# Casting five weight blocks straight into the weight ring and copying them to scratch afterwards

### What is the reference?

```python
h = rmsnorm(x, norm1_g)
xa, ga, q, k, v, gr, sa, sb = split(h @ w_in)
ya = gelu(ga) * rg_lru(causal_conv4(xa))
ret = chunkwise_retention(rope(q), rope(k) * 64 ** -0.5, v)
yb = silu(gr) * head_rmsnorm(ret)
m = sigmoid(sa) * (ya @ w_branch_a) + sigmoid(sb) * (yb @ w_branch_b)
x = x + m @ w_out
x = x + square(relu(rmsnorm(x, norm2_g) @ w_ff1)) @ w_ff2
out = rmsnorm(x, norm_f_g)
```

### Which lines change?

Blocks 5 to 9 (gr, sa, sb) get no cast to scratch of their own. In the first own tile GpSimd loads them with a cast straight into the slot, at set points of its program, and SyncE copies each from the slot to scratch. The other eight casts (10 to 13, 23, 25, 27, 29) are all issued in the prefix, 1, 2, 3 and 2 behind the four tiles, and the five that were issued in and behind the first own tile are gone. Behind prefix tile 3 GpSimd no longer waits for the x of tile 5. On SyncE the copies of four of the five first blocks move behind the rotary load of tile 4, and x of tile 5 behind the copy of gr. Slots that held blocks 5 to 9 wait for their copy before they are loaded again.

```diff
-PREFIX_CASTS = (0, 2, 3, 3)
+SOFT_FIRST = (5, 6, 7, 8, 9)
+PREFIX_CASTS = (1, 2, 3, 2)
...
-            name = ("l_s%d" if key[1] in SOFT else "l_w%d") % s
+            once = key[0] == NST and key[1] in SOFT_FIRST
+            soft = key[1] in SOFT or once
+            name = ("l_s%d" if soft else "l_w%d") % s
             w_uses[name] += 1
-            (w_soft if key[1] in SOFT else w_loads).append((key[1], s, in_slot[s], w_end[in_slot[s]]))
+            before = in_slot[s] if in_slot[s][0] == NST and in_slot[s][1] in FIRST + SOFT_FIRST else None
+            (w_soft if soft else w_loads).append((key[1], s, before, w_end[in_slot[s]]))
             w_place[key] = (s, name, 16 * w_uses[name])
+            if once:
+                w_keeps.append((key[1], s, 16 * w_uses[name], w_first[key]))
...
-    CAST_REST = [5, 6, 7, 8, 9, 10, 11, 12, 13, 23, 25, 27, 29]
+    CAST_REST = [10, 11, 12, 13, 23, 25, 27, 29]
...
-            for s in range(3):
-                keep(s)
+            keep(FIRST[0], 0, 16)
             sync.dma_start(out=cb, in_=cb_d).then_inc(sems["l_cb"], 16)
             load_x(4)
             load_rotary(3)
-            keep(3)
-            keep(4)
+            load_rotary(4)
+            for s in range(1, 5):
+                keep(FIRST[s], s, 16)
+            keeps = list(w_keeps)
+
+            def keep_upto(pos):
+                while keeps and keeps[0][3] <= pos:
+                    b, s, val, _pos = keeps.pop(0)
+                    keep(b, s, val)
+
+            keep_upto(w_keeps[0][3])
             load_x(5)
-            load_rotary(4)
+            load_rotary(5)
             for i, (b, s, before, (_pos, freed)) in enumerate(w_loads):
-                if i == 2:
-                    load_rotary(5)
+                keep_upto(_pos)
                 q.wait_ge(freed[0], freed[1])
-                if before[0] == NST and before[1] in FIRST:
+                if before:
                     q.wait_ge(f"l_c{before[1]}", 16)
...
-                q.wait_ge(*x_in(st + 2, 0))
-                q.wait_ge(*x_in(st + 2, 7))
+                ahead = min(st + 2, NST)
+                q.wait_ge(*x_in(ahead, 0))
+                q.wait_ge(*x_in(ahead, 7))
...
             def first_main(st):
                 for j in range(4):
                     gated_in(st - 1, j)
+                load_blocks(walk_pos["xa", st, 3])
...
-                cast(1)
                 decayed_k(st, 1)
                 rope("k", st, 3)
+                load_blocks(walk_pos["k", st, 3])
...
                 decayed_k(st, 2)
+                load_blocks(walk_pos["v", st, 3])
                 ret_gate(st, 0)
...
                 gated_in(st, 1)
+                load_blocks(walk_pos["ga", st, 3])
                 ret_gate(st, 3)
...
-                    if st == NST and j in (0, 4):
-                        cast(1)
...
-                    if st == NST and u in (4, 12):
-                        cast(1)
```

More of the change, by code:

```diff
@@ L538, in build_nc @@
     w_end = {}
+    w_first = {}
+    w_keeps = []
     for pos, (kind, st, i) in enumerate(walk):
@@ L543, in build_nc @@
                 w_order.append(key)
+                w_first[key] = pos
             w_end[key] = (pos, finished(kind, st, i))
@@ L631, in _, with keep @@
             load_x(3)
-            def keep(s):
-                q.wait_ge(f"l_s{s}", 16)
-                if s == 0:
+            def keep(b, s, val):
+                q.wait_ge(f"l_s{s}", val)
+                if b == FIRST[0]:
                     q.wait_ge("l_half", 16)
-                sync.dma_start(out=scr[FIRST[s]], in_=wring[:, s, :]).then_inc(sems[f"l_c{FIRST[s]}"], 16)
-            for s in range(3):
-                keep(s)
+                sync.dma_start(out=scr[b], in_=wring[:, s, :]).then_inc(sems[f"l_c{b}"], 16)
+            keep(FIRST[0], 0, 16)
             sync.dma_start(out=cb, in_=cb_d).then_inc(sems["l_cb"], 16)
```

### What does the profiler show before the change?

One profiled execution on the slowest core, in us unless ns is written; L12 is line 12 of the kernel. 1 busy time (PEld: TensorE's weight loads), 2 busy tenths in 40 slices (PEclk: granted clock), 3 DMA queues, 4 the chain that ended last, 5 costly groups with the idle time before them and its releaser, 6 DMA issues.

```text
span 1080.5 us, 16458 instructions; the slowest of 8 cores (1073.6 to 1080.5 us)
## 1 busy us (share of the span) xinstructions
PE 1009.7 (93%) x5185; PEld 469.0 (43%) x5185; DVE 518.8 (48%) x770; ACT 497.2 (46%) x797; POOL 470.7 (44%) x482
## 2 busy tenths in 40 slices
PE   4898897779999999999999999999999999999996
PEld 1343333334444445444444454444444544444455
DVE  2879997664656414235565143256461442430024
ACT  3888883485445524234455433334653323143211
POOL 1243235336438944206278633052696340446400
PEclk9999999899999999999999999999999999999998
DMA  8899989454969994576377736674668465598632
GB/s 177 244 232 185 195 153 127 94 200 117 187 132 158 168 210 114 170 264 207 84 152 156 166 109 186 225 212 128 129 142 181 106 184 181 145 160 172 151 89 78
DMA packets 25923, 174.77 MB, mean 162 GB/s; under 512 B 2896, under 2 KB 5072, under 8 KB 6992
## 3 DMA queue, kind: packets, MB, share of 16 engines
q0 software_dynamic: 8976, 73.93, 41.8%
q1 hardware_dynamic: 16000, 93.50, 26.0%
q10 hardware_dynamic: 864, 6.29, 1.4%
HBM read 229.28 MB, written 27.26 MB: 237 GB/s over the span
## 4 chain that ended last, share of the span: by engine, by line
PE 73%; DVE 7%; issue 6%; DMA 5%; ACT 5%; POOL 4%; DVEq 0%; ACTq 0%; POOLq 0%; SPq 0%
PE psF L864 19%; PE psF L851 16%; PE psP L710 11%; PE psP L732 8%; PE psF L833 5%; DMA sb_wring<-scr 3%; PE psF L710 3%; PE psX L825 3%; PE psY L825 2%; DVE sb_R L1455 2%; DMA sb_wring<-wblk 2%; ACT L914 1%; PE psP L843 1%; PE psS L700 1%; PE psF L843 1%
## 5 line engine op out<-in xcount | busy, mean ns | idle before, releaser
L851 PE MATMUL psF<-sb_h,sb_wring 128*128 128x512 bf16 x1024 | 231.9, 379 | 2.9 <-ACT sb_rl L1179 2.6
L864 PE MATMUL psF<-sb_hid,sb_wring 128*128 128x512 bf16 x928 | 209.6, 379 | 0.0
L1914 POOL TENSOR_TENSOR sb_hid<-sb_rl 128x512 bf16<-128x512 f32 x128 | 137.6, 1078 | 127.7 <-ACT sb_rl L1179 124.9
L710 PE MATMUL psP<-sb_h,sb_wring 128*128 128x512 bf16 x608 | 151.4, 388 | 13.3 <-DVE sb_h L1405 9.1
L851 PEld LDWEIGHTS psF<-sb_h,sb_wring 128*128 128x128 bf16 x1024 | 99.7, 98 | 125.5 <-issue 6.5
L732 PE MATMUL psP<-sb_wring,sb_h 128*128 128x512 bf16 x592 | 141.5, 382 | 11.6 <-DMA sb_wring<-scr 7.4
L1179 ACT ACTIVATE sb_rl<-psF 128x512 f32<-128x512 f32 x128 | 75.9, 596 | 141.3 <-PE psF L851 112.4
L864 PEld LDWEIGHTS psF<-sb_hid,sb_wring 128*128 128x128 bf16 x928 | 88.3, 98 | 98.6
L710 PEld LDWEIGHTS psP<-sb_h,sb_wring 128*128 128x128 bf16 x608 | 59.8, 99 | 94.2 <-issue 30.4
L732 PEld LDWEIGHTS psP<-sb_wring,sb_h 128*128 128x128 bf16 x592 | 57.3, 98 | 82.0 <-issue 17.0
L1405 DVE SCALAR_TENSOR_TENSOR sb_h<-sb_x,sb_ca,sb_rstd 128x512 bf16<-128x512 f32 x88 | 62.9, 768 | 24.8 <-ACT sb_rstd L983 24.8
(11 more groups left out here) (211 smaller groups left out, 1439.0 us busy)
## 6 DMA issues: line engine op xcount, KB each, us to landing
sb_wring<-scr SPq DMA_DIRECT2D x67, 1024.0 KB, 6.8
sb_wring<-wblk POOLq DMA_DIRECT2D x52, 1024.0 KB, 10.6
scr<-wblk POOLq DMA_DIRECT2D x13, 1024.0 KB, 17.9
sb_x<-xt SPq DMA_DIRECT2D x10, 1024.0 KB, 17.3
outT<-sb_x ACTq DMA_DIRECT2D x6, 1024.0 KB, 6.8
scr<-sb_wring SPq DMA_DIRECT2D x5, 1024.0 KB, 30.8
sb_x<-xt POOLq DMA_DIRECT2D x2, 1280.0 KB, 7.7
sb_x<-xt SPq DMA_DIRECT2D x4, 512.0 KB, 7.8
```

What stands on the lines that cost most here:

```text
L710: ins = pe.matmul(out, lhsT=w3[:, c, cols], rhs=h1(st)[:, c, :], start=(c == 0), stop=(c == 7))
L851: ins = pe.matmul(out, lhsT=w3[:, c, (u % 4) * 128:(u % 4 + 1) * 128], rhs=H[1][:, c, :], start=(c == 0), stop=(c == 7))
L864: ins = pe.matmul(out, lhsT=w3[:, f, :], rhs=hid[:, f, :], start=(f == 0), stop=(f == 31))
L1914: p.tensor_tensor(out=hid[:, u, :], in0=rl[u % 2], in1=rl[u % 2], op=ALU.mult).then_inc(sems["p_hid"], 1)
```

### How fast was the old version?

| what | value |
|---|---|
| median of 3 runs | 1082.3 us (1082.1 to 1083.32) |
| the profiled execution | 1082.27 us, span of its slowest core (core 3) 1080.5 us |
| spans of the eight cores | 1073.6 to 1080.5 us |
| PE busy | 1009.7 us, 93% of the span |
| DVE, ACT, POOL busy | 48%, 46%, 44% |
| chain that ended last | PE 73%, DVE 7%, issue 6%, DMA 5% |
| issues `sb_wring<-scr` on SyncE's queue | 67, median 6.8 us to landing |
| issues `sb_wring<-wblk` on GpSimd's queue | 52, median 10.6 us |
| issues `scr<-wblk` (casts) on GpSimd's queue | 13, median 17.9 us |
| issues `scr<-sb_wring` on SyncE's queue | 5, median 30.8 us |

### Did it help?

Run time went down by 1.1%.

The changed kernel takes 1070.45 us (median of 4, the kernel before 1082.2 us beside it): ratio 0.9893, 95% interval 0.9879 to 0.9907, 11.75 us less. The profiled execution took 1070.75 us; its slowest core (core 7) has a span of 1069.0 us, and the other cores 1063.3 to 1068.1 us. The ratios and intervals leave out executions in which one die ran at a lower clock (one of the four here), the medians count them, and where two of four were such, the times of the other two are given.

A forecast was written before the change was run, and what follows sets the result against it. The prediction took gr's transfer to bound the kernel: about 5 of 7.4 us of wait and up to 1.8 us of slow matmuls go, VectorE gives back 1 or 2 us; about minus 5 us, 1077.3 us, range 1072.5 to 1083.5 us.

The forecast's parts named there:

- what bounds the kernel there: Where the change acts, one transfer binds: gr's block, requested at 160.95 us, lands 31.12 us later, and TensorE waits 7.4 us.
- the landing: gr, as a cast load behind two casts on the same queue, lands at 178 to 190 us; TensorE needs it at 184.9 us.
- the casts at about 141 us: Without GpSimd's 15.94 us wait for x of tile 5, two casts instead of three are issued near 141 us.
- their end at 168 to 172 us: The three casts of 113.12 us and these two, at 10 to 12 us each, end near 168 to 172 us.
- the later loads of sa and sb have slack: The loads of weight blocks sa and sb, later than gr's, have slack; no size was given.
- about 5 of the 7.4 us: Of TensorE's 7.4 us wait for gr, about 5 us go on average.
- VectorE's chain, right behind, gives back 1 or 2 us: Right behind TensorE's wait for gr and the slow matmuls, VectorE's chain gives back 1 or 2 us of the gain.
- up to 1.8 us of slow matmuls: Behind the wait for gr, up to 1.8 us go from eight matmuls that took 3.57 us, against 1.74 us before it.
- The sum of about 5 us: All terms of the change together: about minus 5 us for the kernel, predicted at 1077.3 us.

### Why was the prediction wrong: the cause was named, its size was not?

**The main cause.** The kernel became 11.75 us faster (1082.2 to 1070.45 us) because the weight block gr now lands at 181.0 us, 2.5 us before TensorE wants it, and no longer at 192.1 us, 7.4 us after. gr lands in time because the casts that compete with it (GpSimd's transfers of other weight blocks into the DRAM scratch) were issued at 142.9 us and not at 157.2 us, GpSimd no longer waiting there for x of tile 5, the input of the second own tile. With that wait and the early load of x put back into the changed kernel, everything else left as it is, it took 1082.47 us, and gr landed at 191.3 us; with x loaded early but not waited for it took 1069.8 to 1070.1 us, and gr landed at 181.1 us. (x stood ahead of the rotary table in the one and behind it in the other; TensorE and VectorE waited for the table in neither.) Within the run with the wait put back, the four cores whose casts went out before 150 us waited 3.6 to 5.0 us for gr, the four whose casts went out after 155 us 8.0 to 9.3 us. So the wait is what counted, and neither the 2 MB of x nor the straight load: with gr loaded from scratch as before, but as the oldest transfer on its queue, the kernel took 1070.79 us. On the slowest core 7.4 us of the gain are this wait, 1.7 us the lower clock that followed it, and 2.6 us waits for VectorE, one of whose instructions was stretched by GpSimd's work behind the late casts. The forecast was a gain of about 5 us.

**Right: what bounds the kernel there, and the landing.** The prediction put the casts at about 141 us (142.9 us measured), their end at 168 to 172 us (the second was issued at 143.4 us and took 28.0 us, so 171.4 us), and gr's landing at 178 to 190 us (181.0 us). It also said that the later loads of sa and sb have slack; TensorE waits for none of them.

**Wrong: the term "about 5 of the 7.4 us" for TensorE's wait for gr.** gr was to land between 178 and 190 us and was needed at 184.9 us. At 178 us all 7.4 us are saved, at 190 us 2.3 us, and 5 us is the mean of the two; yet the middle of the range, 184 us, saves all of it as well. Nor did the landing spread over the range: gr's load took 17.9 to 19.1 us on all eight cores, and the wait went from all eight, where it had been 4.3 to 8.8 us. The term was 7.4 us.

**Wrong: "VectorE's chain, right behind, gives back 1 or 2 us".** The prediction took this off the gain. Behind gr nothing was given back (TensorE was 1.0 us quicker there), and ahead of gr, where the prediction had no term, 2.6 us of waits for VectorE went as well. In the kernel before, TensorE waited for VectorE's rotary results there:

```profile
169.90 1.89 PE L732 MATMUL psP<-sb_wring,sb_h 128*128 128x512 bf16 x8 [0.44 <-DVE sb_rt L1482]
174.35 1.89 PE L732 MATMUL psF<-sb_wring,sb_h 128*128 128x512 bf16 x8 [2.13 <-DVE sb_h L1482]
```

VectorE was late behind one convolution instruction of 6.12 us. VectorE's timeline of the kernel before, then of the changed one:

```profile
158.11 6.12 DVE L1424 SCALAR_TENSOR_TENSOR sb_hid<-sb_xa_ext,sb_ca,sb_hid 128x512 f32<-128x512 f32 x1 [0.51 <-ACT sb_hid L1002]
```

```profile
159.81 1.76 DVE L1441 SCALAR_TENSOR_TENSOR sb_hid<-sb_xa_ext,sb_ca,sb_hid 128x512 f32<-128x512 f32 x1 [0.52 <-ACT sb_hid L1019]
```

The same instruction takes 0.75 us elsewhere. It overlapped GpSimd's four multiplications, which in the kernel before came behind the late casts, from 158.74 to 163.7 us; it ended 0.5 us after them. TensorE's longer wait follows the length of that instruction: 2.1 us on all eight cores of the kernel before, where it took 5.5 to 6.4 us; with the wait for x put back into the changed kernel, 1.1 us on the core where it took 4.5 us, 0.4 us where it took 3.7 us, and none where it took less. While gr was late these 2.6 us were hidden inside its wait, and a prediction that only looks at the longest wait does not see them: with the wait for x put back, the slowest core had lost its waits for VectorE, and the kernel still took 1082.47 us, as gr came 8.7 us late. Once gr is in time, they are worth their full length. That last step was read from the traces and not isolated by a run: the run that brought gr in time in the old kernel moved the casts onto sa and so hid its own gain.

**The sum as it was.** On the slowest core of either kernel: 7.4 us of gr's wait, 2.6 us of waits for VectorE and 0.5 us that no wait in the trace accounts for (10.5 us ahead of gr), 1.7 us in gr's first eight matmuls (3.57 us at a granted clock of 0.50, 1.89 us at 1.00), 1.0 us behind them, less 1.7 us by which the later core started later: 11.5 us of span. The term "up to 1.8 us of slow matmuls" was right, at 1.7 us. The sum of about 5 us came out too small by 2.4 us for gr's wait, 1 or 2 us taken off for VectorE behind gr, and 2.6 us not counted ahead of it; the other terms nearly cancel.

**How queue order decides.** gr's megabyte took 4.7 us when the casts had been moved behind it and the DMA engines were nearly idle, 17.7 us from scratch with three casts on the other queue, the first of them done, and on the slowest cores 30 to 33 us with x of tile 5 or four copies of weight slots to scratch ahead of it on its own queue, or with three casts just issued on the other one. The Trainium skill, page "DMA: Bandwidth & Descriptors", section "Queues, rings and completion order", states that each DMA engine takes turns between the queues that have work for it, a packet at a time; the traces agree, since a transfer on one queue was slowed by, but did not stand behind, the casts on the other: in the kernel before gr landed within half a microsecond of the last of the three casts (192.1 and 191.7 us), where by itself it takes 4.7 us. What stood ahead on the same queue landed first: in the changed kernel gr follows the last cast by 9.6 us (171.4 to 181.0 us), and with the four copies ahead of it it landed at 194.4 us, behind the last of them at 190.1 us.

**Why no single part does it.** In the old kernel, the wait taken away alone made it slower, 1093.18 us: the rotary table of tile 4, behind x of tile 5 on SyncE's queue, then took 64.2 us and held VectorE 23.5 us. The change also moves that table ahead of the copies and of x, and with it there the wait could go, whether x was loaded right behind the table or behind gr; no run moved the table alone. Nor does moving the casts out of the way help: with three of them behind gr in the old kernel, gr landed in 4.7 us, and TensorE waited 12.7 us for sa instead; 1082.53 us. As these runs read, the transfers of this stretch have to be done by then; what can be won is that they start early (no gap on GpSimd's queue) and that those with slack (four copies, x of tile 5) are the ones that are late.

### What carries over to other kernels?

When one load ends the longest wait, ask of every queue what was issued ahead of it and when, and look for an engine that held back its issues for something that it did not need. A wait that paces one queue may protect an urgent transfer on another: before it is taken away, the urgent ones are moved to the front. And behind the longest wait shorter ones are hidden; a sum for taking it away should go through the waits ahead of it as well, and through the clock behind it.

### What did the runs show of the hardware?

An instruction of VectorE with two SBUF inputs took 6.12 us in place of 0.75 us while GpSimd ran four multiplications back to back at full speed (2.50 us for two); in the changed kernel, where the same four ran from 156.86 us on, each side gave way a little (1.76 us on VectorE, 2.93 us for two on GpSimd). The Trainium skill, page "GPSIMD Engine Reference", section "Key points", states that GpSimd shares its SBUF interfaces with VectorE and contends with VectorE's instructions that have two SBUF inputs; both traces agree with that. Which of them gives way goes, in these traces, with the casts. On the twelve cores where casts were issued right ahead of the four multiplications (all eight of the kernel before, four of the changed kernel with the wait for x put back) GpSimd kept 2.5 us for two, and one VectorE instruction took 2.8 to 6.4 us. On the other four of that run, whose casts went out 5 to 6 us before the four, and on all eight of the changed kernel, GpSimd took 2.9 us and VectorE 1.8 us. Lateness alone does not do it: with three casts of the kernel before moved behind gr's load, GpSimd's four started as late (up to 157.8 us) with no cast ahead of them, took up to 3.4 us for two, and VectorE's instructions 0.73 to 1.75 us. Why casts right ahead should decide it was not tested.
